# RWKV chunk matrices of a hybrid decoder step kept as 64-column diagonal blocks, multiplied in 64x64 quarters of the array

**Profiler page.** How to read it: one execution, slowest core, us unless ns; L and a number is a source line. 1 busy time by engine, 2 the same in 40 slices (tenths; PEclk the granted TensorE clock), 3 DMA queues, 4 the chain that set the end, 5 groups by cost and what they waited for, 6 DMA issues and landing times.

```text
span 1779.6 us, 26495 instructions
## 1 busy us (share of the span) xinstructions
PE 1714.3 (96%) x10147; PEld 1459.5 (82%) x10147; DVE 1409.0 (79%) x1714; ACT 939.0 (53%) x976; POOL 15.2 (1%) x32
## 2 busy tenths in 40 slices
PE   7998999999999999899999999999999999999996
PEld 6976889899998987688877888777887878787885
DVE  4878866576654887877578989898998989898995
ACT  4534323243333552432335777776767767776774
POOL 1000000000001000000000000000000000000000
PEclk9999999999999999999998999999999999999999
DMA  7523313355552442231545989898988989899970
GB/s 274 193 100 112 111 74 109 120 214 187 178 195 92 155 167 91 105 131 55 202 184 219 357 326 352 327 341 329 354 342 327 357 328 350 328 357 347 340 300 25
DMA packets 59597, 402.85 MB, mean 226 GB/s; under 512 B 8704, under 2 KB 9376, under 8 KB 11600
## 3 DMA queue, kind: packets, MB, share of 16 engines
q1 hardware_dynamic: 54432, 393.73, 59.2%
q0 software_dynamic: 1600, 3.97, 0.7%
q10 hardware_dynamic: 3440, 3.41, 0.5%
HBM read 396.60 MB, written 4.49 MB: 225 GB/s over the span
## 4 chain that ended last, share of the span: by engine, by line
PE 84%; DVE 11%; ACT 2%; issue 1%; DMA 1%; POOL 0%; DVEq 0%; ACTq 0%; SPq 0%; POOLq 0%
PE mA L2220 54%; PE mW L2220 28%; DVE slots_rounded L1552 1%; PE mA L2128 1%; DMA slots<-in_w_in_dram 1%; DVE SQ L1482 1%; DVE SCR L1397 1%; PE mW L2223 0%; DVE V L1984 0%; PE mW L2105 0%; DVE SCR L1711 0%; DVE SQ L1960 0%; DVE BIG L1780 0%; DVE SQ L1963 0%; ACT L926 0%
## 5 line engine op out<-in xcount | busy, mean ns | idle before, releaser
L1182 DVE TENSOR_TENSOR ring_low<-ring,WH 128x2048 fp32r<-128x2048 f32 x216 | 491.0, 2287 | 38.3 <-ACT WH L793 37.7
L793 ACT ACTIVATE WH<-ring 128x2048 fp32r<-128x2048 f32 x212 | 405.7, 1920 | 119.1 <-PE mA L2220 79.2
L2220 PE MATMUL mA<-XH,slots_rounded 128*128 128x264 f32 x1696 | 361.7, 289 | 2.8 <-DVE SCR L1464 2.8
L2220 PEld LDWEIGHTS mA<-XH,slots_rounded 128*128 128x128 f32 x1696 | 277.9, 189 | 9.0 <-issue 5.0
L2220 PE MATMUL mA<-WH,XEH 128*128 128x512 f32 x704 | 281.3, 400 | 2.4 <-issue 2.4
L2220 PE MATMUL mA<-WH,XEL 128*128 128x512 f32 x704 | 275.8, 392 | 0.0
L2220 PE MATMUL mA<-ring_low,XEH 128*128 128x512 f32 x584 | 230.2, 394 | 0.6 <-issue 0.6
L2220 PE MATMUL mA<-XL,slots_rounded 128*128 128x264 f32 x672 | 192.6, 287 | 0.0
L2220 PEld LDWEIGHTS mA<-WH,XEH 128*128 128x128 f32 x704 | 132.5, 188 | 35.2 <-issue 4.7
L2220 PEld LDWEIGHTS mA<-WH,XEL 128*128 128x128 f32 x704 | 132.6, 188 | 32.2
L1182 DVE TENSOR_TENSOR more_low<-more_ring,WH 128x2048 fp32r<-128x2048 f32 x48 | 109.8, 2288 | 31.9 <-ACT WH L793 31.8
(11 more groups left out here) (456 smaller groups left out, 3036.8 us busy)
## 6 DMA issues: line engine op xcount, KB each, us to landing
ring<-in_moe_dram SPq DMA_DIRECT2D x216, 1024.0 KB, 4.8
slots<-in_w_in_dram SPq DMA_DIRECT2D x58, 1024.0 KB, 4.8
more_ring<-in_moe_dram SPq DMA_DIRECT2D x48, 1024.0 KB, 4.9
slots<-in_ffn_up_dram SPq DMA_DIRECT2D x22, 1024.0 KB, 5.3
slots<-in_ffn_down_dram SPq DMA_DIRECT2D x12, 1024.0 KB, 4.8
slots<-in_w_branch_dram SPq DMA_DIRECT2D x8, 1024.0 KB, 4.7
slots<-in_w_out_dram SPq DMA_DIRECT2D x8, 1024.0 KB, 4.9
con<-in_const_dram SPq DMA_DIRECT2D x1, 1441.5 KB, 14.4
```

Source lines behind the costliest of these rows:

```text
L793: nact.activation(WH[:, HI_SLOT[j % PAIR], :], expert_slot(j), ACT.Copy).then_inc(weights_hi, 1)
L1182: v.tensor_tensor(expert_low(j), expert_slot(j), WH[:, HI_SLOT[j % PAIR], :].bitcast(F32), ALU.subtract)\
L2220: return nc.tensor.matmul(out, w, x, start=start, stop=stop, skip_group_check=True)
```

**Old kernel.**

| what | value |
|---|---|
| time, median of 3 runs | 1779.14 us (1778.77 to 1785.32) |
| profiled execution, its own time | 1781.61 us |
| span in the profile | 1779.6 us, 26495 instructions |
| PE busy | 1714.3 us (96%), x10147 |
| PEld busy | 1459.5 us (82%), x10147 |
| DVE busy | 1409.0 us (79%), x1714 |
| ACT busy | 939.0 us (53%), x976 |
| DMA, over the span | 402.85 MB, mean 226 GB/s |
| chain of waits, by engine | PE 84%, DVE 11%, ACT 2%, issue 1%, DMA 1% |

**Computes.**

```python
def _rwkv7_scan(r, decay, k, v, kk, a, S0):
    def step(S, inp):
        r_t, w_t, k_t, v_t, kk_t, a_t = inp
        sa = jnp.einsum('bhij,bhj->bhi', S, -kk_t)
        S = (S * w_t[:, :, None, :] + sa[..., None] * (kk_t * a_t)[:, :, None, :]
             + v_t[..., None] * k_t[:, :, None, :])
        return S, jnp.einsum('bhij,bhj->bhi', S, r_t)
    xs = tuple(jnp.moveaxis(t, 1, 0) for t in (r, decay, k, v, kk, a))
    S, ys = lax.scan(step, S0, xs)
    return jnp.moveaxis(ys, 0, 1), S
```

**Modification.** Diagonal blocks side by side, products by quarter.

A matrix that was 128 rows by 128 columns per head, with zeros off the two diagonal blocks, becomes 128 rows by 64 columns: rows 0 to 63 hold the first chunk's block, rows 64 to 127 the second's. Masks shrink to 64 columns. Each product becomes products of 64x64 stationary blocks, addressed by halves of the partitions of the operands and of the output; the mask passes and copies from PSUM handle half as many columns. At `rw.y` the part from the state goes to a bank of its own, and VectorE adds it (one copy becomes a copy and a sum). The tables `PE_FILL`, `ACT_FILL` and `DVE_FILL` are the same.

```diff
-        NB, MKS = ar(4, 256), ar(4, 256)
+        NB, MKS = ar(4, P), ar(4, P)
...
-                    nact.activation(P2, mW[:, 0, :], ACT.Copy)
-                    nact.activation(P2T, mW[:, 1, :], ACT.Copy).then_inc(*act_of.step("rw.p2", g))
+                    nact.activation(P2, mW[:, 0, 0:256], ACT.Copy)
+                    nact.activation(P2T, mW[:, 1, 0:256], ACT.Copy).then_inc(*act_of.step("rw.p2", g))
...
-                    v.tensor_tensor(NB, WF[:, 0:1024].rearrange("p (h t) -> p h t", h=4), mid(C("mb", 256), 4), MUL)
-                    done(v.tensor_tensor(MKS, WF[:, 1024:2048].rearrange("p (h t) -> p h t", h=4), mid(C("mk", 256), 4), MUL),
-                         "rw.bk", g)
+                    v.tensor_tensor(by_head(NB), mW[:, 0:2, 0:256].rearrange("p e (j t) -> p e j t", j=2), all_heads(C("mb")), MUL)
+                    done(v.tensor_tensor(by_head(MKS), mW[:, 2:4, 0:256].rearrange("p e (j t) -> p e j t", j=2),
+                                         all_heads(C("mk")), MUL), "rw.bk", g)
...
-                    for e in range(2):
-                        m2 = mW[:, e, 0:256].rearrange("p (h t) -> p h t", h=2)
-                        v.tensor_tensor(ND[:, 2 * e:2 * e + 2, :], m2, mid(C("ml16"), 2), MUL)
-                        v.tensor_tensor(NO[:, 2 * e:2 * e + 2, :], m2, mid(C("mlo"), 2), MUL)
-                    v.tensor_tensor(QT, NB[:, :, 0:P], mid(C("ident"), 4), ADD)
+                    low = mW[:, 0:2, 0:P].rearrange("p e (j t) -> p e j t", j=2)
+                    v.tensor_tensor(by_head(ND), low, all_heads(C("ml16", 64)), MUL)
+                    v.tensor_tensor(by_head(NO), low, all_heads(C("mlo", 64)), MUL)
+                    v.tensor_tensor(QT, NB[:, :, 0:64], mid(C("i64", 64), 4), ADD)
...
-                    done(v.tensor_copy(OO[:, 0:2, P * g:P * g + P], mW[:, 2, 0:256].rearrange("p (j t) -> p j t", j=2)),
-                         "rw.y", g)
+                    out = OO[:, 0:2, P * g:P * g + P].rearrange("p j (c t) -> p c j t", c=2)
+                    link(v.tensor_copy(out, mW[:, 1, 0:256].rearrange("p (c j t) -> p c j t", c=2, j=2)))
+                    done(v.tensor_tensor(out, out, mW[:, 2:4, 0:P].rearrange("p c (j t) -> p c j t", j=2), ADD), "rw.y", g)
...
+                TILES = (0, 0), (1, 1), (0, 1), (1, 0)
+                def half(i):
+                    return slice(64 * i, 64 * i + 64)
...
-                            for e in range(2):
-                                rows = slice(64 * e, 64 * e + 64)
-                                ins = mm(mW[:, first + e, 256 * j:256 * j + 256], w[rows, j, tok],
-                                         AR[rows, j, g, :, :].rearrange("p a t -> p (a t)"))
+                            for c, e in TILES:
+                                ins = mm(mW[half(c), first + e, P * j:P * j + P].rearrange("p (a t) -> p a t", a=2),
+                                         w[half(e), j, tok][:, half(c)], AR[half(e), j, g, :, half(c)])
...
-                        for e in range(2):
-                            mm(mW[:, e, P * j:P * j + P], AR[64 * e:64 * e + 64, j, g, 0, :], BT[64 * e:64 * e + 64, j, tok])
+                        for c, e in TILES:
+                            mm(mW[half(c), e, 64 * j:64 * j + 64], AR[half(e), j, g, 0, half(c)], BT[half(e), j, tok][:, half(c)])
...
-                        ins = mm(mW[:, 2, 64 * h:64 * h + 64], MKS[:, n, 0:P], VTK[:, g, 64 * h:64 * h + 64])
+                        for c in range(2):
+                            ins = mm(mW[half(c), 2, 64 * h:64 * h + 64], MKS[half(c), n, 0:64], VTK[half(c), g, 64 * h:64 * h + 64])
...
                     def four(bank, w, x):
                         for n in range(4):
-                            ins = mm(mW[:, bank, P * n:P * n + P], w[:, n, 0:P], x[:, n, 0:P])
+                            for c in range(2):
+                                ins = mm(mW[half(c), bank, 64 * n:64 * n + 64], w[half(c), n, 0:64], x[half(c), n, 0:64])
...
                             o = mW[:, bank, :].rearrange("p (a n) -> p a n", a=2)[:, :, 64 * h:64 * h + 64]
-                            ins = mm(o, w[:, n, 0:P], x[:, :, 64 * h:64 * h + 64])
+                            for c in range(2):
+                                ins = mm(o[half(c)], w[half(c), n, 0:64], x[half(c), :, 64 * h:64 * h + 64])
...
                     for j in range(2):
                         for w, x in ((VTK, MKS), (ZZ, NB)):
-                            for e in range(2):
-                                h, n, p0 = 2 * j + e, 2 * e + j, 64 * e
-                                mm(mW[p0:p0 + 64, 2, P * j:P * j + P], w[:, g, 64 * h:64 * h + 64], x[:, n, P:2 * P],
-                                   w is VTK, False)
-                        for c in (0, 1):
-                            for e in range(2):
-                                p0 = 64 * e
-                                ins = mm(mW[p0:p0 + 64, 2, P * j + 64 * c:P * j + 64 * c + 64], SS[p0:p0 + 64, j, 2 * g + c, :],
-                                         AR[p0:p0 + 64, j, g, 1, 64 * c:64 * c + 64], False, c == 1)
+                            for c, e in TILES:
+                                h, n = 2 * j + e, 2 * e + j
+                                mm(mW[half(e), 2 + c, 64 * j:64 * j + 64], w[half(c), g, 64 * h:64 * h + 64],
+                                   x[half(c), n, 64:P], w is VTK, w is ZZ)
+                        for c in range(2):
+                            for e in range(2):
+                                ins = mm(mW[half(e), 1, P * c + 64 * j:P * c + 64 * j + 64], SS[half(e), j, 2 * g + c, :],
+                                         AR[half(e), j, g, 1, half(c)])
```

More of the change, by code:

```diff
@@ L192, in _const_cols @@
     for name, n in (("ident", P), ("mean", 1), ("mean4", 1), ("ones", TP), ("tri", P), ("iota", P), ("eps", 1),
-                    ("bo", P), ("bom", P), ("mb", 256), ("mk", 256), ("ml16", P), ("mlo", P),
+                    ("bo", P), ("bom", P), ("mb", P), ("mk", P), ("ml16", 64), ("mlo", 64), ("upto", P),
                     ("i64", 64), ("neg", P), ("gv", 256), ("gy", 256), ("gm", 256), ("reset", TP)):
@@ L210, in put @@
         c[:m.shape[0], CC[name]:CC[name] + m.shape[1]] = m
-    b64, b16 = s // 64 == t // 64, s // 16 == t // 16
+    b64 = s // 64 == t // 64
     put("ident", np.eye(P))
@@ L218, in constants @@
     put("mean4", np.full((P, 1), 2.0 / D))
[L219 to L222, removed]
+    row, at = s % 64, np.arange(64)[None, :]
+    near = row // 16 == at // 16
+    put("mb", np.concatenate([-1.0 * (near & (row < at)), -1.0 * (row <= at)], 1))
+    put("mk", np.concatenate([1.0 * (row < at), 1.0 * (row <= at)], 1))
+    put("ml16", -1.0 * (near & (at < row)))
+    put("mlo", -1.0 * (~near & (at < row)))
+    put("upto", 1.0 * (b64 & (s <= t)))
     put("i64", 1.0 * (i[:, None] % 64 == np.arange(64)[None]))
@@ L529, in program @@
         dead = BIG[:, TMQ * T:TMO * T]
-        ND, NO, P2, P2T = (dead[:, 512 * i:512 * i + 512].rearrange("p (a b) -> p a b", a=4) for i in range(4))
-        P4, P4T, QT, ET = (sq8[:, 512 * i:512 * i + 512].rearrange("p (a b) -> p a b", a=4) for i in range(4))
+        ND, NO, P2, P2T = (dead[:, 256 * i:256 * i + 256].rearrange("p (a b) -> p a b", a=4) for i in range(4))
+        P4, P4T, QT, ET = (sq8[:, 512 + 256 * i:512 + 256 * i + 256].rearrange("p (a b) -> p a b", a=4) for i in range(4))
         EXPS = dead[:, 0:3 * 512].rearrange("p (a b t) -> p a b t", a=3, t=TP)
@@ L1086, in _ @@
                     act.wait_ge(*pe_of.at("rw.p2", l, g))
-                    nact.activation(P2, mW[:, 0, :], ACT.Copy)
-                    nact.activation(P2T, mW[:, 1, :], ACT.Copy).then_inc(*act_of.step("rw.p2", g))
+                    nact.activation(P2, mW[:, 0, 0:256], ACT.Copy)
+                    nact.activation(P2T, mW[:, 1, 0:256], ACT.Copy).then_inc(*act_of.step("rw.p2", g))
                     fill(f"rw.p4{g}")
                     act.wait_ge(*pe_of.at("rw.p4", l, g))
-                    nact.activation(P4, mW[:, 0, :], ACT.Copy)
-                    nact.activation(P4T, mW[:, 1, :], ACT.Copy).then_inc(*act_of.step("rw.p4", g))
+                    nact.activation(P4, mW[:, 0, 0:256], ACT.Copy)
+                    nact.activation(P4T, mW[:, 1, 0:256], ACT.Copy).then_inc(*act_of.step("rw.p4", g))
                     fill(f"rw.p8{g}")
                     act.wait_ge(*pe_of.at("rw.p8", l, g))
-                    nact.activation(P2, mW[:, 0, :], ACT.Copy).then_inc(*act_of.step("rw.p8", g))
+                    nact.activation(P2, mW[:, 0, 0:256], ACT.Copy).then_inc(*act_of.step("rw.p8", g))
                     fill(f"rw.et{g}")
                     act.wait_ge(*pe_of.at("rw.et", l, g))
-                    nact.activation(ET, mW[:, 0, :], ACT.Copy).then_inc(*act_of.step("rw.et", g))
+                    nact.activation(ET, mW[:, 0, 0:256], ACT.Copy).then_inc(*act_of.step("rw.et", g))
                     fill(f"rw.wt{g}")
```

(23 more changed lines are left out.)

**Outcome.** Change in run time: -1.1%.

| what | before | after |
|---|---|---|
| time, median of 8 runs each, on the same chip | 1782.55 us (1778.77 to 1785.47) | 1763.65 us (1756.82 to 1771.75) |
| ratio after to before | | 0.9894, 95% interval 0.9875 to 0.9913 |
| profiled execution's span | 1779.6 us | 1762.5 us |

The kernel is faster by 1.06%, which is 18.9 us. First the page of the kernel after: busy time of each engine, its share of the span, and its instructions.

What follows compares the result with a forecast made beforehand. TensorE, busy 96% of the span, was taken to bound the kernel where the change acts. The terms 8.3 - 1.2 + 1.5 + 4 gave 12.6 us saved, so 1766 us, with a range of 1755 to 1775.

Steps and rivals of the forecast that it cites:

- nine products of the inverse: `four` in the RWKV stage: 16 records of 64 columns take 0.66 us instead of 0.89, saving 8.3 us in all.
- its four applications: `apply` after the inverse: doubled records of 128 columns take 0.96 us against 0.89, losing 1.2 us over 16 calls.
- scores, and the wait for their masks: RWKV stage: 32 shorter score records save about 1.5 us; half-width masks cut TensorE's 5.0 us wait by about 4 us.
- products after the scores: RWKV stage, the products that follow the scores: taken as about even.
- results: RWKV stage, the result products: taken as about even.
- The premise that what leaves TensorE's own list leaves the end: RWKV stage: a microsecond off TensorE's list shortens the kernel; copies and masks matter only where TensorE waits for them.
- the nearest row: State products in the earlier timeline: 16 records of 64x64 blocks in 0.66 us, used to price `four`.
- The strongest way to the slower side: RWKV stage: diagonal blocks not side by side at 128 columns; about 1795 us; slower by over 0.5% had chance 0.06.

**Why the prediction came out right, and where its sum was off.**

The forecast was 1766 us, faster by 12.6 us, in a range of 1755 to 1775. Measured were 1763.65 us beside 1782.55 for the kernel before (ratio 0.9894, 0.9875 to 0.9913), so 18.9 us. Direction and mechanism held; the gain was half as large again as forecast. That 1766 lies so near to 1763.65 is in part luck: it was counted from 1779.14 us, the median of three earlier runs, and the terms below missed in both directions.

The main cause: the products of 64x64 blocks overlap in time when neighbours lie in different quarters of the array, and the masks and copies between them are half as wide. It takes both. With the same products ordered one quarter at a time the RWKV stage (from the first scores to the head norm) took 88.99 us a layer, against 79.24 with the change and 88.26 before it: no gain was left. With the quarters in turn but masks and copies at their old width it took 83.39 us, so 8.3 of the 18.0 us in the two stages went. These losses aren't shares that add up, since each shows only while the other engine is fast.

The Trainium skill ("TensorEngine Tiling (Array Packing)", Key Properties) says that tiles of the array can load weights and multiply in parallel; the trace agrees, with 0.61 us for 16 records in alternating quarters and 0.89 us for the same 16 in two runs of one quarter each.

By steps, in us over both layers, from the timelines of TensorE:

| step | forecast | measured | in the first group, before to after |
|---|---|---|---|
| nine products of the inverse | -8.3 | -13.2 | 8.12 to 4.83 |
| its four applications | +1.2 | +2.1 | 3.48 to 4.02 |
| scores, and the wait for their masks | -1.5 and -4 | -4.4 | 6.20 to 5.13 |
| products after the scores | 0 | -2.8 | 1.56 to 0.85 |
| results | 0 | -4.0 | 1.93 to 0.93 |
| other work between them | 0 | +4.3 | |
| sum | -12.6 | -18.0 | |

- The premise that what leaves TensorE's own list leaves the end held, but not everywhere: it failed in the stretch from the scores to the next products.
- The inverse was the largest term and the one most mis-sized. It was priced by the nearest row, state products at 0.66 us for 16 records, read up to the whole-array work behind them. The diagonal blocks took 0.61 us when whole-array work followed and 0.52 when another step followed at once, as it does for five of the nine. That the price is overlap and not size was shown by issuing one quarter's four products before the other's: 0.89 us, the old time.
- The applications, which keep their column count, lose a little, as forecast: 16 records of 128 columns in two quarters took 0.97 to 1.02 us, where eight on the whole array took 0.81 to 0.91.
- The products after the scores and the results were taken as about even, and that was wrong. Their records use all four quarters or both diagonal ones, and cost 27 and 19 ns each (0.85 us by 32, 0.93 by 48) where the state products had 41. The 2.8 us of the products after the scores could be kept only because the masks behind them had shrunk too: with wide ones 2.4 us came back as waiting.
- The scores' gain and the wait's gain were added, and they are the same time. VectorE's list sets that stretch: it works through other pieces until 2.8 us after the scores' end. The stretch shrank by the 1.07 us that two masks lost. With the scores slowed from 1.03 to 1.52 us it stayed 5.13 us long, the wait shrank from 1.21 to 0.72 us, and the stage kept its 79.24 us.
- Only the score masks were counted among the masks and copies. With all of them at their old width TensorE waits 2.4 us in all for the masks ahead of the inverse and 1.2 us for a later sum and a later copy. Before the change they cost it next to nothing, because the slower products covered them: in the first group TensorE took 5.26 us from the products after the scores to the inverse, and VectorE was done with the masks and copies there 0.05 us earlier; with the change TensorE is there after 4.56.
- Not foreseen: 4.3 us come back in the whole-array work between quarter products. The eight records at one place took 1.17 us where they had 1.04. That the added changes of tiling mode cause it is argued from that place, not isolated by a run.
- The strongest way to the slower side (diagonal blocks that don't run side by side) names the right condition: the order alone decides, and with one quarter's products in a row, which overlap only where two runs meet, the kernel took 1789.6 us in one run.

**What to carry to other kernels.**

Where many small products stand in TensorE's list, order them so that neighbours lie in different quarters of the array; the same products ordered by quarter gained nothing here. Before a wait is counted as a gain, look on the other engine for what stands ahead of the operation waited for: if that engine is full, only what leaves its own list shortens the stretch, and a faster producer just waits longer. When products get faster, look again at the copies and masks that they used to cover.

**What the hardware showed that was not expected.**

- The two diagonal quarters overlap although both write the same PSUM bank (at different partitions): 16 records of a `four`, with whole-array work behind them, took 0.61 us in turn against 0.89 in two runs of one quarter each.
- Records of different quarters start out of the order of issue: with each quarter's products in a row, the first record of a `four` started at 229.03 us, ahead of a record of the `four` issued before it, in the other quarter, at 229.08.
- The price of a score record of 128 columns depends on its neighbours: 32 ns with four quarters in turn (1.03 us by 32), 48 ns with two (1.52), 78 ns with one quarter's eight records in a row (2.50, overlap at the seams included).
- Quarter work beside whole-array work has a price at the seam: 1.17 us for eight whole-array records that took 1.04 between whole-array products.
